# The first three tokens of a segment's convolution in a hybrid recurrent layer: computed once per head from the border tokens instead of once per segment from kept products

## The chip, the cores and the metric

The kernel runs on the 8 cores of one Trainium2 chip, one prompt sequence and one eighth of the sample sequences on each core, with no exchange between cores. Each core has five engines with instruction streams of their own: PE (matmul), DVE (vector), ACT (scalar functions), POOL (elementwise work and DMA issue) and SP (DMA issue). They run in the order in which the program is written and meet only through semaphores. The metric is the device time of the slowest core, in microseconds (us).

## The reference

One layer. The input is normalised and projected to several streams. The part that the change touches is the branch of the gated delta rule, with 8 heads of 128 channels for each of q, k and v:

```python
def causal_depthwise_conv(x, buf, w):
    T = x.shape[1]
    xp = jnp.concatenate([buf.astype(x.dtype), x], axis=1)
    y = sum(xp[:, i:i + T] * w[i].astype(x.dtype) for i in range(CONV_W))
    return y, xp[:, xp.shape[1] - (CONV_W - 1):]

z = jnp.einsum('btd,de->bte', u, w_in)
qkv, gdn_conv_new = causal_depthwise_conv(gdn_qkv, gdn_conv_buf, gdn_conv_w)
qkv = jax.nn.silu(qkv).astype(jnp.float32)
q, k, v = jnp.split(qkv, [GDN_KEY_W, 2 * GDN_KEY_W], axis=-1)
q = l2_normalize(q.reshape(B, T, GDN_HEADS, GDN_DK)) * (GDN_DK ** -0.5)
k = l2_normalize(k.reshape(B, T, GDN_HEADS, GDN_DK))
```

CONV_W is 4: an output token is a weighted sum of the projected values of its own token and of the three before it. With q, k and v, a decay g and a factor beta, a chunked recurrence with a triangular inverse follows, then a norm, a gate and two projections. A second branch (RG-LRU) has a convolution of the same width and a scan. The prompt has 2048 tokens a core; the last three projected values of q, k and v are an output too.

## The kernel before

**Units and steps.** After a setup phase (to about 108 us) comes a loop of 36 steps, to about 930 us, then the merge phase with the output projections. A unit is one head and 512 tokens: 8 heads times 4 segments, and two sample units (16 and 33), which makes 34. Unit 0 is head 0, segment 1; unit 8 is head 2, segment 1. Step t takes unit t through projection and convolution, unit t-1 through the triangular inverse, and unit t-2 through the recurrence, while the RG-LRU runs three units ahead. The order of each engine's work within a step is a list of calls in `pe_program`, `act_program`, `dve_program` and `pool_program`; each call is for a unit and does nothing where it has none.

**The convolution.** The projection of one of q, k, v for 512 tokens is eight matmuls into one of two PSUM banks that take turns (`pe_z0`, `pe_z1`, L575 and L582). ACT writes the product with the last tap to the tile `cv` (`act_tap`, L1128); DVE adds the three others, each shifted by one token (`dve_conv`, L1613); ACT takes SiLU of `cv` (`act_silu`), which gives kq or vf. A bank holds only its own segment. The first three tokens of segments 2 to 4 lack the products of the segment before. So DVE copies the last three columns of the bank to `zc` when it is done with it (L1619), and this copy is also what gives the bank back to PE; POOL makes the missing partial sums `fx` from them in the next step (`pool_fx`, L2033 to L2039, five instructions); and DVE adds `fx` to columns 0 to 2 (L1609) ahead of the first long tap. In segment 4 the copy goes to the output stage `stg_gc` instead.

**What is behind it.** From the SiLU of k POOL makes squares (`pool_sqk`, L2064), PE sums them, and DVE makes from the sums a factor `nbr` (`dve_rk`, L1663). POOL forms `gB` from it and a decay matrix (L2131), DVE `p0` from `gB` (L1687), and POOL `y1` from `p0` (L2140). PE transposes y1 (`pe_nT`, L718), DVE makes `nA` (L1708), and the six rounds of the inverse begin (PE L732 and L741, DVE L1714, ACT L1252). In a step POOL's order is: dsub (L2113), laa, dmsk (L2120), fx, kg (L2093), lb, out, sqk, lfx, kd (L2103), lig (L2189), weight loads, gB, lout, a weight cast, qt, lbx, y1. The dd of dsub and dmsk goes to ACT's exponential (L1246). DVE runs the scan of the RG-LRU (L1851) right behind `nbr`.

## Time and profile before

| what | us |
|---|---|
| median of 3 runs (lowest to highest) | 1333.23 (1333.11 to 1382.45) |
| the profiled execution, its own time | 1331.56 |
| its span on the slowest core, core 3 | 1329.7 |
| spans of the 8 cores | 1318.5 to 1329.7 |
| busy over the span: PE / DVE / ACT / POOL | 1054.9 / 876.3 / 845.9 / 759.1 |
| convolution taps on DVE (L1613), 288 | 213.1 |
| small corrections on DVE (L1609), 72 | 15.3 |
| copies to zc (L1619), 72 | 10.7 |

Busy time is the sum of instruction durations of one engine; on DVE one instruction begins shortly before the one ahead of it ends, so what an instruction costs its engine is the distance from its start to the next one's. "Idle before" is the time that an engine stood still ahead of an instruction, and the name behind the arrow is what ended it; where a timeline shows none, the engine came straight from the instruction before. Times within the loop are from the start of the span.

### The profile page before, as it was taken

What the parts mean: (1) busy time and instruction counts of PE and PEld (TensorE: products, weight loads), DVE (VectorE), ACT (ScalarE), POOL (GpSimd) and SP (SyncE); (2) the same over time, 40 slices, a digit from 0 to 9 for tenths busy, and PEclk for the clock granted to TensorE, in tenths of its full rate; (3) what the DMA queues carried; (4) which work ended last, traced back from release to release, by engine and by line L of the source; (5) the groups of instructions that cost most, each with busy time, mean ns of one, the idle gap of its engine ahead of it and who ended that gap; (6) DMA issues with size and microseconds to landing.
All of it is one profiled execution on the core that took longest, in us unless ns stands there. A gap on an engine that the chain in (4) does not pass through costs nothing.

```text
span 1329.7 us, 28629 instructions; the slowest of 8 cores (1318.5 to 1329.7 us)
## 1 busy us (share of the span) xinstructions
PE 1054.9 (79%) x7379; PEld 605.7 (46%) x7379; DVE 876.3 (66%) x1814; ACT 845.9 (64%) x1616; POOL 759.1 (57%) x945
## 2 busy tenths in 40 slices
PE   2556878788787777878878887776767999999994
PEld 2342445445444444535444454444543544445572
DVE  3664889999999978898898988985151332222221
ACT  3753788888888878778778877776201124445463
POOL 3233677868877787887788788664230122223332
PEclk9767999999999989999999999887568999999997
DMA  9601251542624443455264432535346641313222
...
DMA packets 90187, 118.15 MB, mean 89 GB/s; under 512 B 8521, under 2 KB 62921, under 8 KB 88754
## 3 DMA queue, kind: packets, MB, share of 16 engines
...
## 4 chain that ended last, share of the span: by engine, by line
PE 46%; issue 16%; DVE 13%; ACT 11%; POOL 8%; DMA 4%; DVEq 1%; POOLq 1%; ACTq 0%; SPq 0%
PE ps L983 18%; PE ps L575 5%; PE ps L1003 4%; PE ps L582 4%; DVE s_cv L1613 4%; DVE s_rw L1714 2%; DMA s_xt<-xp 2%; PE ps L914 2%; PE ps L732 2%; PE ps L741 2%; ACT L1292 2%; ACT s_yT L1252 2%; DMA s_gx<-go_scratch 1%; ACT s_rs L1292 1%; ACT s_cv L1128 1%
## 5 line engine op out<-in xcount | busy, mean ns | idle before, releaser
L1613 DVE SCALAR_TENSOR_TENSOR s_cv<-ps,s_vecs,s_cv 128x509 f32<-128x509 f32 (+2 forms) x288 | 213.1, 740 | 19.9 <-ACT s_cv L1128 17.2
L575 PE MATMUL ps<-s_xn,s_gw 128*128 128x512 bf16 x512 | 143.6, 406 | 38.9 <-DVE s_zc L1619 22.4
L1714 DVE TENSOR_TENSOR s_rw<-ps,s_p2I 128x512 bf16<-128x512 f32 x196 | 134.1, 684 | 35.1 <-PE ps L732 34.4
L1252 ACT CAST s_yT<-ps 128x512 bf16<-128x512 f32 x192 | 111.8, 582 | 51.7 <-PE ps L741 51.1
L582 PE MATMUL ps<-s_xn,s_gw 128*128 128x512 bf16 x512 | 139.3, 397 | 1.8 <-ACT s_wT L1268 1.3
L983 PE MATMUL ps<-s_xn,s_mw 128*128 128x512 bf16 (+2 forms) x640 | 126.4, 351 | 12.7 <-DMA s_mw<-mw_scratch 12.7
L1901 DVE SCALAR_TENSOR_TENSOR s_ms<-s_ms,ps 128x512 f32<-128x512 f32 (+2 forms) x80 | 47.6, 607 | 133.1 <-PE ps L983 124.1
L2285 POOL TENSOR_TENSOR s_mgd<-s_ms 128x512 bf16<-128x512 f32 (+2 forms) x40 | 44.0, 1104 | 133.3 <-DVE s_ms L1901 133.3
L2296 POOL TENSOR_TENSOR s_yt<-s_yt,s_xr 128x1024 f32<-128x1024 f32 x17 | 40.0, 2355 | 113.2 <-DVE s_yt L1916 113.2
L732 PE MATMUL ps<-s_nA,s_yT 128*128 128x128 bf16 x768 | 75.7, 222 | 32.4 <-ACT s_yT L1252 29.5
L1442 ACT ACTIVATE s_ms<-ps 128x512 f32<-128x512 f32 (+2 forms) x80 | 40.2, 533 | 95.9 <-PE ps L983 95.7
L1916 DVE SCALAR_TENSOR_TENSOR s_yt<-s_yt,s_ssD,s_npb 128x1024 f32<-128x1024 f32 x17 | 22.6, 1328 | 112.6 <-ACT s_ssD L1072 112.6
L983 PEld LDWEIGHTS ps<-s_xn,s_mw 128*128 128x128 bf16 x640 | 63.1, 99 | 69.8 <-issue 16.6
L1128 ACT ACTIVATE s_cv<-ps,s_vecs 128x509 f32<-128x509 f32 (+1 forms) x96 | 65.8, 687 | 43.6 <-PE ps L582 43.2
L741 PE MATMUL ps<-s_yT,s_rw 128*128 128x128 bf16 x768 | 77.0, 225 | 11.2 <-DVE s_rw L1714 10.7
L732 PEld LDWEIGHTS ps<-s_nA,s_yT 128*128 128x128 bf16 x768 | 53.6, 99 | 70.2 <-issue 47.9
L609 PE MATMUL ps<-s_xn,s_lw 128*128 128x512 bf16 x256 | 69.8, 397 | 15.8 <-ACT s_lsg L1422 15.4
L575 PEld LDWEIGHTS ps<-s_xn,s_gw 128*128 128x128 bf16 x512 | 45.3, 102 | 81.3 <-issue 52.3
L1810 DVE SCALAR_TENSOR_TENSOR s_xc<-ps,s_vecs,s_xc 128x509 f32<-128x509 f32 (+2 forms) x96 | 71.3, 743 | 3.6
L1455 ACT COPY s_yt<-ps 128x512 f32<-128x512 f32 x34 | 19.8, 586 | 83.8 <-PE ps L1003 83.8
L2093 POOL TENSOR_TENSOR s_kg<-s_k,s_egc 128x512 bf16<-128x512 bf16 x34 | 35.6, 1048 | 61.4 <-ACT s_k L1236 61.4
L983 PE MATMUL ps<-s_lx,s_mw 128*128 128x512 bf16 (+2 forms) x320 | 66.9, 353 | 2.5 <-DMA s_gx<-go_scratch 2.5
...
## 6 DMA issues: line engine op xcount, KB each, us to landing
...
```

The lines of the kernel that those rows point to most:

```text
L575: e.matmul(self.bank(b), lhsT=self.gw[h % 2][j][:, k, :], rhs=self.xn[:, k, s * 512:s * 512 + 512], start=(k == 0), stop=False)
L582: ins = e.matmul(self.bank(self.z_bank[(j, q)]), lhsT=self.gw[h % 2][j][:, k, :], rhs=self.xn[:, k, s * 512:s * 512 + 512], start=False, s ...
L609: e.matmul(self.bank(b), lhsT=self.lw[g % 2][j][:, k, :], rhs=self.xn[:, k, s * 512:s * 512 + 512], start=(k == 0), stop=False)
L732: ins = e.matmul(self.bank(3)[:, c * 128:(c + 1) * 128], lhsT=y[:, c, :], rhs=nA[:, c, :], start=True, stop=True)
L741: ins = e.matmul(self.bank(3)[:, c * 128:(c + 1) * 128], lhsT=self.rw[0][:, c, :], rhs=y[:, c, :], start=True, stop=True)
L983: ins = e.matmul(self.bank(b)[:, 0:n], lhsT=self.mw[c][:, j, k, :], rhs=x, start=(k == 0), stop=(k == KC - 1))
L1003: ins = e.matmul(self.bank(b), lhsT=self.mgd[s % 2][:, k, o * 128:(o + 1) * 128], rhs=self.wout16[:, k, hf * 512:(hf + 1) * 512], start=(k ...
L1128: e.activation(out=self.cv[j][0][:, a:512], in_=self.bank(self.z_bank[(j, q)])[:, a:512], func=AF.Identity, scale=self.vecs[:, blk:blk + 1 ...
L1252: e.copy(out=self.pick(self.yT, self.yTS, q)[:], in_=self.bank(3).rearrange(G3, t=128)).then_inc(*self.y_ok.up((q, k)))
L1613: ins = e.scalar_tensor_tensor(out=out[:, sh:512], in0=z[:, 0:512 - sh], scalar=w, in1=out[:, sh:512], op0=ALU.mult, op1=ALU.add)
L1714: e.tensor_tensor(out=self.rw[0][:], in0=self.bank(3).rearrange(G3, t=128), in1=self.p2I[:].unsqueeze(1).broadcast_to([128, 4, 128]), op=A ...
L1810: ins = e.scalar_tensor_tensor(out=xc[:, sh:512], in0=z[:, 0:512 - sh], scalar=wc(i), in1=xc[:, sh:512], op0=ALU.mult, op1=ALU.add)
```

## The change

The border products are recomputed instead of kept. Once per head, in the step of its first segment, PE multiplies the weights of q, k and v with the six tokens around each of the three borders between segments (24 matmuls of 18 columns into bank 2, `pe_zh`), DVE copies the 54 columns to SBUF (`dve_zh`), and POOL forms all nine three-token results per head at once, with all four taps (`pool_fo`, seven instructions on 3x3x3 elements). In segments 2 to 4 POOL copies three columns of that into `cv`: for q and k at the head of the step, for v behind lfx (`pool_fx`). The long taps of DVE leave out columns 0 to 2 there, DVE's small corrections and the copies to `zc` are gone, the last tap itself gives the bank back, and SiLU waits for POOL's copy as well. The three tiles `cv` become one, and `nbr` and `rr` share a tile.

```diff
@@ pe_program @@
             self.pe_z1(e, t, 0)
             self.pe_ls(e, lru(t - 1))
+            self.pe_zh(e, t)
             self.pe_U(e, t - 2, 1)
@@ pe_z0 @@
-        b, before = self.pe_z_take((j, q), (self.sil_ok[3] if j == 3 else self.zc_ok[j], q))
+        b, before = self.pe_z_take((j, q), (self.sil_ok[3] if j == 3 else self.cv_ok[j], q))
@@ new @@
+    def pe_zh(self, e, q):
...
+        if self.m_rel:
+            e.wait_ge(self.m_rel[0].s, self.m_rel[0][self.m_rel[1]])
+        self.m_rel = (self.zh_ok, h)
+        e.wait_ge(self.d_gw[h % 2].s, self.d_gw[h % 2][(h, 3)])
+        for j in range(3):
+            for k in range(KC):
+                x = self.xn[:, k, 509:2045].rearrange("p (b t) -> p b t", t=512)[:, :, 0:6]
+                ins = e.matmul(self.bank(2)[:, 18 * j:18 * j + 18], lhsT=self.gw[h % 2][j][:, k, :], rhs=x, start=(k == 0), stop=(k == KC - 1))
+        ins.then_inc(*self.ph_ok.up(h))
@@ act_silu @@
             e.wait_ge(self.cv_ok[j].s, self.cv_ok[j][q])
+            if head_seg(q)[1]:
+                e.wait_ge(self.fx_ok.s, self.fx_ok[(q, 0)])
@@ dve_program @@
             self.dve_vn(e, t - 2, 1)
+            self.dve_zh(e, t)
             self.dve_conv(e, t, 0, 0)
@@ dve_conv @@
             e.wait_ge(self.tap_ok[j].s, self.tap_ok[j][q])
-            if s:
-                e.wait_ge(self.fx_ok.s, self.fx_ok[q])
-                w3 = V_GCW + 3 * 24 + 8 * j + h
-                t.of(e.scalar_tensor_tensor(out=out[:, 0:3], in0=z[:, 0:3], scalar=self.vecs[:, w3:w3 + 1], in1=self.fx[:, j, :],
-                                            op0=ALU.mult, op1=ALU.add))
...
+        if i == 2 and s == 3:
+            e.tensor_copy(out=self.stg_gc[:, 8 * j + h, :], in_=z[:, 509:512])
+        a = 3 if s else sh
+        ins = e.scalar_tensor_tensor(out=out[:, a:512], in0=z[:, a - sh:512 - sh], scalar=w, in1=out[:, a:512], op0=ALU.mult, op1=ALU.add)
...
-        dst = self.stg_gc[:, 8 * j + h, :] if s == 3 else self.zc[:, j, :]
-        e.tensor_copy(out=dst, in_=z[:, 509:512]).then_inc(*self.zc_ok[j].up(q))
@@ new @@
+    def dve_zh(self, e, q):
...
+        e.wait_ge(self.ph_ok.s, self.ph_ok[h])
+        e.tensor_copy(out=self.zh, in_=self.bank(2)[:, 0:54].rearrange("p (j i) -> p j i", i=18)).then_inc(*self.zh_ok.up(h))
@@ pool_program @@
         for t in range(NSLOT):
+            self.pool_fx(e, t, 0)
             self.pool_dsub(e, t)
...
             self.pool_dmsk(e, t)
-            self.pool_fx(e, t)
             self.pool_kg(e, t - 1)
...
             self.pool_lfx(e, lru(t))
+            self.pool_fx(e, t, 1)
+            self.pool_fo(e, t)
             self.pool_kd(e, t - 1)
@@ new, and pool_fx @@
+    def pool_fo(self, e, q):
...
+        e.wait_ge(self.zh_ok.s, self.zh_ok[h])
+        v = t.of(e.tensor_tensor(out=f, in0=z(0), in1=w(0), op=ALU.mult))
+        for i in range(1, 4):
+            u = t.of(e.tensor_tensor(out=ft, in0=z(i), in1=w(i), op=ALU.mult))
+            e.wait_ge(t.s, max(u, v))
+            ins = e.tensor_tensor(out=f, in0=f, in1=ft, op=ALU.add)
+            if i < 3:
+                v = t.of(ins)
+                e.wait_ge(t.s, v)
+        ins.then_inc(*self.fo_ok.up(h))
+    def pool_fx(self, e, q, v):
...
+        for c in ((2,) if v else (0, 1)):
+            e.wait_ge(self.sil_ok[c].s, self.sil_ok[c][b])
+        e.wait_ge(self.fo_ok.s, self.fo_ok[h])
+        e.tensor_copy(out=self.cv[:, j, 0:3], in_=self.fo[:, j, 3 * s - 3:3 * s]).then_inc(*self.fx_ok.up((q, v)))
```

Two places of POOL's order. First the step of a first segment (unit 8), from the end of lfx to y1 before, and to gB now; `s_edge` is the tile that holds the 54 columns and the results of pool_fo.

```order
L2051 TENSOR_TENSOR s_fxl<-s_fxl,s_fxlt 128x2
L2053 TENSOR_TENSOR s_fxl<-s_fxl,s_fxlt 128x1
L2103 TENSOR_TENSOR s_kd<-s_k_0,s_kdc 128x512
L2189 TENSOR_SCALAR s_li<-s_li 128x512
L2131 TENSOR_TENSOR s_gB<-s_gI,s_nbr 128x512
L2250 TENSOR_TENSOR s_lo<-s_lh,s_lsg 128x512
L2261 DMA mw_scratch<-winr 128x1024
L2084 TENSOR_TENSOR s_qt<-s_kqP,s_Er 128x512
L2206 TENSOR_TENSOR s_lb<-s_li,s_xc 128x512
L2140 AFFINE_SELECT s_yT<-s_p_0 128x512
```

```order
L2099 TENSOR_TENSOR s_fxl<-s_fxl,s_fxlt 128x1
L2066 TENSOR_TENSOR s_edge<-s_edge,s_vecs 128x3x9
L2068 TENSOR_TENSOR s_edge<-s_edge,s_vecs 128x3x9
L2070 TENSOR_TENSOR s_edge<-s_edge 128x3x9
L2068 TENSOR_TENSOR s_edge<-s_edge,s_vecs 128x3x9
L2070 TENSOR_TENSOR s_edge<-s_edge 128x3x9
L2068 TENSOR_TENSOR s_edge<-s_edge,s_vecs 128x3x9
L2070 TENSOR_TENSOR s_edge<-s_edge 128x3x9
L2149 TENSOR_TENSOR s_kd<-s_k_0,s_kdc 128x512
L2235 TENSOR_SCALAR s_li<-s_li 128x512
L2177 TENSOR_TENSOR s_gB<-s_gI,s_few 128x512
```

Seven small instructions now stand between lfx and kd; what follows gB is as before. Second, the head of the step of a second segment (unit 9), from y1 of unit 8 to kg, before and now.

```order
L2140 AFFINE_SELECT s_yT<-s_p_0 128x512
L2113 TENSOR_TENSOR s_dd<-s_Gr,s_gcum 128x512
L2196 TENSOR_TENSOR s_lm<-s_la 128x512
L2120 TENSOR_TENSOR s_dd<-s_dd,s_maskn 128x512
L2033 TENSOR_TENSOR s_fx<-s_zc,s_vecs 128x9
L2034 TENSOR_TENSOR s_fxt<-s_zc,s_vecs 128x3x2
L2035 TENSOR_TENSOR s_fxt<-s_zc,s_vecs 128x3
L2037 TENSOR_TENSOR s_fx<-s_fx,s_fxt 128x3x2
L2039 TENSOR_TENSOR s_fx<-s_fx,s_fxt 128x3
L2093 TENSOR_TENSOR s_kg<-s_k_0,s_egc 128x512
```

```order
L2186 AFFINE_SELECT s_yT<-s_p_0 128x512
L2085 COPY s_cv<-s_edge 128x2x3
L2159 TENSOR_TENSOR s_dd<-s_Gr,s_gcum 128x512
L2242 TENSOR_TENSOR s_lm<-s_la 128x512
L2166 TENSOR_TENSOR s_dd<-s_dd,s_maskn 128x512
L2139 TENSOR_TENSOR s_kg<-s_k_0,s_egc 128x512
```

The five instructions ahead of kg are gone, and one copy stands ahead of dsub.

## Rows read from the trace of the kernel before

Units 8, 9 and 10 are the first, second and third segment of the third head.

**Rows 1.** Stretches: window, length, busy PE, PEld, DVE, ACT, POOL, clock, DMA share, GB/s
```profile
108.00:930.00 822.00, 647.48 (x5127) 376.12 (x5127) 718.06 (x1515) 652.24 (x1267) 622.96 (x812) 0.96 0.42 71
```

**Rows 2.** Waits on POOL, 190 to 930 us: total us, times, longest
```profile
POOL s_kg L2093 <- ACT s_k L1236: 52.5, 30, 4.8
...
POOL s_gB L2131 <- DVE s_nbr L1663: 18.2, 13, 2.5
```

**Rows 3.** Line L718 (transpose of y1), 190 to 930 us: idle before it, us and times
```profile
  POOL s_yT L2140: 15.6, 22
```

**Rows 4.** POOL timeline, unit 8 (first segment): start us, us, instruction, idle before
```profile
299.01 1.04 POOL L2064 TENSOR_TENSOR s_sqk<-s_kqP 128x512 bf16<-128x512 bf16 x1 [1.28 <-ACT s_kqP L1145]
...
301.57 1.05 POOL L2103 TENSOR_TENSOR s_kd<-s_k,s_kdc 128x512 bf16<-128x512 bf16 x1
...
303.18 1.94 POOL L2131 TENSOR_TENSOR s_gB<-s_gI,s_nbr 128x512 f32<-128x512 f32 x1
...
309.27 0.63 POOL L2140 TENSOR_SCALAR_AFFINE_SELECT s_yT<-s_p 128x512 bf16<-128x512 bf16 x1
```

**Rows 5.** PE and DVE timelines at the end of unit 8
```profile
310.05 0.38 PE L718 MATMUL ps<-s_idb,s_yT 128*128 128x128 bf16 x4 [0.52 <-POOL s_yT L2140]
...
310.54 0.69 DVE L1708 TENSOR_TENSOR s_nA<-ps,s_m2I 128x512 bf16<-128x512 f32 x1 [0.35 <-PE ps L718]
```

**Rows 6.** POOL timeline, units 9 and 10 (second and third segment)
```profile
321.03 1.04 POOL L2064 TENSOR_TENSOR s_sqk<-s_kqP 128x512 bf16<-128x512 bf16 x1 [1.24 <-ACT s_kqP L1145]
...
326.22 2.05 POOL L2131 TENSOR_TENSOR s_gB<-s_gI,s_nbr 128x512 f32<-128x512 f32 x1 [2.52 <-DVE s_nbr L1663]
...
332.40 0.63 POOL L2140 TENSOR_SCALAR_AFFINE_SELECT s_yT<-s_p 128x512 bf16<-128x512 bf16 x1
...
343.95 1.04 POOL L2064 TENSOR_TENSOR s_sqk<-s_kqP 128x512 bf16<-128x512 bf16 x1 [1.24 <-ACT s_kqP L1145]
...
351.50 1.10 POOL L2131 TENSOR_TENSOR s_gB<-s_gI,s_nbr 128x512 f32<-128x512 f32 x1
```

**Rows 7.** DVE timeline: the scans of units 8 and 9
```profile
302.56 1.72 DVE L1851 TENSOR_TENSOR_SCAN s_lh<-s_la,s_lh,s_lb 128x512 f32<-128x512 f32 x1
...
326.15 1.29 DVE L1851 TENSOR_TENSOR_SCAN s_lh<-s_la,s_lh,s_lb 128x512 f32<-128x512 f32 x1
```

**Rows 8.** POOL timeline: the small instructions of the correction
```profile
313.66 0.21 POOL L2037 TENSOR_TENSOR s_fx<-s_fx,s_fxt 128x6 f32<-128x6 f32 x1
314.01 0.20 POOL L2039 TENSOR_TENSOR s_fx<-s_fx,s_fxt 128x3 f32<-128x3 f32 x1
```

**Rows 9.** POOL groups by line and form: count, busy us, mean ns, idle before
```profile
L2033 POOL TENSOR_TENSOR s_fx<-s_zc,s_vecs 128x9 f32<-128x9 f32 x24 | 4.8, 199 | 0.0
...
L2245 POOL COPY s_stg_lh<-s_lh 128x1 f32<-128x1 f32 x8 | 1.7, 212 | 0.0
...
L2227 POOL TENSOR_TENSOR s_lb<-s_lb,s_lm 128x64 f32<-128x64 f32 x2 | 0.7, 350 | 0.3
```

**Rows 10.** DVE timeline, unit 9: the two dropped kinds, each with its successor
```profile
316.19 0.22 DVE L1609 SCALAR_TENSOR_TENSOR s_cv<-ps,s_vecs,s_fx 128x3 f32<-128x3 f32 x1
316.33 0.74 DVE L1613 SCALAR_TENSOR_TENSOR s_cv<-ps,s_vecs,s_cv 128x509 f32<-128x509 f32 x1
...
319.26 0.14 DVE L1619 COPY s_zc<-ps 128x3 f32<-128x3 f32 x1
319.33 0.67 DVE L1714 TENSOR_TENSOR s_rw<-ps,s_p2I 128x512 bf16<-128x512 f32 x1
```

**Rows 11.** POOL mask and ACT exponential of unit 9
```profile
311.89 1.15 POOL L2120 TENSOR_TENSOR s_dd<-s_dd,s_maskn 128x512 f32<-128x512 f32 x1
...
313.38 0.63 ACT L1246 ACTIVATE s_gI<-s_dd 128x512 f32<-128x512 f32 x1
```

**Rows 12.** PE timeline: eight matmuls of 16 columns, and a wait in unit 9
```profile
80.11 0.41 PE L500 MATMUL ps<-s_wba,s_xn 128*128 128x16 bf16 x8
...
319.66 0.38 PE L575 MATMUL ps<-s_xn,s_gw 128*128 128x512 bf16 x1 [0.73 <-DVE s_zc L1619]
```

More of the change, by code:

```diff
@@ L230, in tensors @@
             self.Gr, self.Er = sb(p, "Gr", [128, 4, 128]), sb(p, "Er", [128, 4, 128])
-            self.cv = [ring(p, "cv%d_" % j, 1, [128, 512]) for j in range(3)]
-            self.zc, self.fx, self.fxt = sb(p, "zc", [128, 3, 3]), sb(p, "fx", [128, 3, 3]), sb(p, "fxt", [128, 3, 3])
+            self.cv = sb(p, "cv", [128, 3, 512])
+            edge = sb(p, "edge", [128, 3, 36])
+            self.zh, self.fo, self.fot = edge[:, :, 0:18], edge[:, :, 18:27], edge[:, :, 27:36]
             self.cvS = sb(p, "cvS", [128, 128])
@@ L238, in tensors @@
             self.t1, self.nk = ring(p, "t1_", NB["t1"], [128, 4]), ring(p, "nk", NB["nk"], [128, 4])
-            self.rr, self.nbr = ring(p, "rr", 1, [128, 4]), ring(p, "nbr", NB["nbr"], [128, 4])
+            few = sb(p, "few", [128, 4, 4])
+            self.rr, self.nbr = [few[:, 3, :]], [few[:, i, :] for i in range(NB["nbr"])]
             self.k16, self.v2 = ring(p, "k16_", NB["k16"], [128, 4, 128], BF16), ring(p, "v2_", NB["v2"], [128, 4, 128], BF16)
@@ L584, in pe_z1 @@
         ins.then_inc(*self.z_ok[j].up(q))
+    def pe_zh(self, e, q):
+        if not prompt(q) or head_seg(q)[1]:
+            return
+        h = head_seg(q)[0]
+        if self.m_rel:
[7 more added lines that the diff above has]
+        ins.then_inc(*self.ph_ok.up(h))
     def pe_zs(self, e, q):
@@ L1127, in act_tap @@
         a = 3 if s else 0
-        e.activation(out=self.cv[j][0][:, a:512], in_=self.bank(self.z_bank[(j, q)])[:, a:512], func=AF.Identity, scale=self.vecs[:, blk:blk + 1]).then_inc(
+        e.activation(out=self.cv[:, j, a:512], in_=self.bank(self.z_bank[(j, q)])[:, a:512], func=AF.Identity, scale=self.vecs[:, blk:blk + 1]).then_inc(
             *self.tap_ok[j].up(q))
@@ L2027, in pool_fx @@
+    def pool_fx(self, e, q, v):
         if not prompt(q) or head_seg(q)[1] == 0:
             return
-        t, h, b = self.pool_step, head_seg(q)[0], back(q, 1)
-        w = lambda i, n: self.vecs[:, V_GCW + 24 * i:V_GCW + 24 * i + 24].rearrange("p (j e) -> p j e", e=8)[:, :, h:h + 1].broadcast_to([128, 3, n])
-        for j in range(3):
-            e.wait_ge(self.zc_ok[j].s, self.zc_ok[j][b])
-        e.tensor_tensor(out=self.fx[:], in0=self.zc[:], in1=w(0, 3), op=ALU.mult)
-        e.tensor_tensor(out=self.fxt[:, :, 0:2], in0=self.zc[:, :, 1:3], in1=w(1, 2), op=ALU.mult)
@@ L2035, in pool_fx @@
-        v = t.of(e.tensor_tensor(out=self.fxt[:, :, 2:3], in0=self.zc[:, :, 2:3], in1=w(2, 1), op=ALU.mult))
-        e.wait_ge(t.s, v)
-        v = t.of(e.tensor_tensor(out=self.fx[:, :, 0:2], in0=self.fx[:, :, 0:2], in1=self.fxt[:, :, 0:2], op=ALU.add))
-        e.wait_ge(t.s, v)
-        e.tensor_tensor(out=self.fx[:, :, 0:1], in0=self.fx[:, :, 0:1], in1=self.fxt[:, :, 2:3], op=ALU.add).then_inc(*self.fx_ok.up(q))
+        h, s = head_seg(q)
+        b, j = back(q, 1), slice(2, 3) if v else slice(0, 2)
```

28 lines of the change are left out of this document (20 added, 8 removed).

## The prediction

> **What bounds the kernel now.** I read the stretches first: in the loop, 108 to 930 us, DVE is busy 718 of 822 us, PE 647, ACT 652, POOL 623 [rows 1]. DVE is the fullest engine, and the change takes instructions from it, so the next question is whether DVE is what ends each unit. I answer that from POOL, PE and DVE timelines of four neighbouring units (8 is a head's first segment, 9 its second, 10 its third, 11 its fourth).
>
> Take the stretch from POOL's sqk to POOL's y1 of the same unit, and from there to the next sqk. In unit 8 sqk starts at 299.01 and y1 at 309.27: 10.26 us [rows 4]. From that y1 to the sqk of unit 9, at 321.03, are 11.76 us; from the y1 of unit 9, 332.40, to the sqk of unit 10, 343.95, are 11.55 us [rows 4, 6]. The second stretch hardly varies, so a unit's length is set by what lies between sqk and y1. The y1 releases a transpose on PE, which waited 0.52 us for it, and nA on DVE waits 0.35 us for that transpose [rows 5]. PE sat idle for y1 in 22 cases from 190 us on [rows 3]. Both engines work in a fixed order, so whatever delays y1 delays everything behind it.
>
> What sets y1 differs by segment. In unit 8 no idle time is shown before kd, gB or y1: POOL is working without a break [rows 4]. In unit 9 POOL waits 2.52 us for DVE's nbr before gB [rows 6], and such waits come 13 times, 18.2 us in all [rows 2]: there DVE ends last. In unit 10 POOL issues weight loads and gB shows no wait [rows 6]: POOL again.
>
> **A price that changes with its place.** The gB of unit 8 takes 1.94 us and begins inside DVE's scan of 302.56 to 304.28; that of unit 10 takes 1.10 [rows 4, 6, 7]. The gB of unit 9 starts with its scan and takes 2.05. So POOL loses some 0.84 us in unit 8 to the scan, and whatever POOL instruction lies under the scan would lose it instead.
>
> **The change, part by part.**
>
> *Removed on DVE.* In segments 2 to 4 the three small corrections: each 0.22 us long, but the next instruction starts 0.14 us after it [rows 10]. In segments 1 to 3 the three copies of the border products: 0.07 us each from start to start [rows 10]. The fourth segment's copy stays and moves one place forward. That is 0.63 us of DVE in segments 2 and 3, 0.42 in segment 4, 0.21 in segment 1.
> Only what lies between y1 and the nbr of the next unit can shorten a unit, and only where POOL waits for nbr. There lie two corrections and two copies (q and k), 0.42 us; those of v lie ahead of nA, which waits anyway [rows 5]. Part of it meets PE waits behind a released bank [rows 12], so I take 0.35 us for segment 2 and, with only the corrections gone, 0.25 for segment 4: 8 x 0.35 + 8 x 0.25 = **4.8 us gained**. The upper bound is all of it in the three later segments, 8 x (0.63 + 0.63 + 0.42) = 13.4 us; the lower bound is none, if POOL's own work ends last there too.
>
> *Removed on POOL.* Five small instructions a unit in segments 2 to 4, two of them behind a wait: 5 x 0.2 + 2 x 0.14 = 1.3 us [rows 8, 9]. They stand ahead of kg, and POOL then waits for ACT's k: 52.5 us over 30 units, some 1.7 us each [rows 2]. **Nothing gained**; this wait grows. If that cover were gone it would be 24 x 1.3 = 31 us.
>
> *Added on POOL, once a head, between sqk and kd.* Seven instructions on 27 elements a partition. The 9-element one takes 0.199 us, a 64-element one 0.350 [rows 9], so I take 0.25. Where one waits for the one before, 0.14 us lie between the end at 313.87 and the start at 314.01 [rows 8]; five of the seven do. 7 x 0.25 + 5 x 0.14 = 2.45 us, and overlaps of starts bring it to 2.4. Bounds: 2.0 with every one at 0.20, 3.15 with every one at 0.35.
> In unit 8 they would run from 301.6 to 304, under the scan; gB then starts behind it and falls to the 1.10 us of unit 10, which gives back 0.84. What the seven lose to the scan lies between nothing and its 1.29 us [rows 7]; I take 1.0, since gB of unit 9 lost 0.95 to the whole of one. So y1 comes 2.4 - 0.84 + 1.0 = 2.55 us later. Bounds: 2.0 - 0.84 = 1.2, and 3.15 - 0.84 + 1.29 = 3.6. Nothing covers it, as POOL has no idle time there and PE waits for y1 [rows 4, 5]. The first head I leave out, since the pipeline is still filling there, so it counts seven times: 17.9 us, less 0.5 where PE is late by itself: **17.4 us lost** (8 to 25).
> Behind these seven are queued kd, li, gB, lo, a weight cast, qt, lb and y1. Their other readers come later: kd and lb in the next step; p0 on DVE needs gB and will stand 0.6 us, ahead of an nA that stands longer.
> By the rule of the Trainium skill (SBUF: State Buffer, section "SBUF: two separate sides") a DVE instruction with two SBUF inputs and a GpSimd one that reads SBUF take the shared port pair by turns, the later one standing for the whole of the earlier. The scan has two such inputs. By that rule the seven would lose the full 1.29 us, and this term would be 7 x 2.85 - 0.5 = 19.4 us; that gB of unit 9 took 2.05 us against 1.10 speaks for most of it.
>
> *Added on POOL, twice a unit in segments 2 to 4.* A copy of 0.21 us [rows 9]. Ahead of kd it is covered in segments 2 and 4 by the wait for nbr; in segment 3 nothing covers it in six of eight heads: with its wait 0.24 x 6 = **1.4 us lost**. The one at the head of a step delays the mask, whose end at 313.04 stands 0.34 us ahead of ACT's exponential [rows 11]. That hides most of it; I take 0.05 x 24 = **1.2 us lost** (0 to 24 x 0.24 = 5.8).
>
> *Added on PE.* 24 matmuls of 18 columns a head. Eight of 16 columns take 0.41 us together [rows 12], so 24 take at most 1.2 and, one starting behind the other, more like 0.8. PE waits 0.73 us for a bank just behind that place, even in unit 9 where sixteen wider matmuls stand in it [rows 12]. The r on DVE behind it may come 0.3 us later, but in a first segment POOL ends last. **Nothing**; with that cover gone, 8 x 0.8 = 6.4 us.
>
> *Added on DVE.* One copy of 54 columns a head from PSUM, in the place of three 0.07 us copies: nothing. Banks come free one small copy earlier: it is in the 0.35 above.
>
> **Sum.** 17.4 + 1.4 + 1.2 - 4.8 = **15.2 us** lost. The profiled execution took 1331.56 us, with a span of 1329.7 on its slowest core; the median of the runs is 1333.23, 1.7 above. The sum makes 1346.8 of the first and 1348 of the second; I write 1347.
>
> **Rivals.**
> *A: the delay is absorbed, and the kernel is level or a little faster.* This needs slack behind y1 in first segments. For it: PE waited for y1 22 times in some 30 units, so in some it was late by itself [rows 3], and DVE is idle for 104 us of the loop [rows 1]. If the delay were absorbed by half and DVE's saving came through as taken, 8.7 + 2.6 - 4.8 = +6.5; if all of it vanished and half of the upper bound of DVE came through, -7: 1326 to 1340. Against it: the 11.76 and 11.55 us behind y1, alike after two different segments. It decides if POOL shows a wait of 2.5 us or more before gB in first segments.
> *B: slower by over 2%.* The seven instructions walk four dimensions, and no row has this shape. At 0.5 us each they take 4.2 us, y1 comes 4.65 us later, and 7 x 4.65 + 1.4 + 5.8 - 4.8 = +35: 1368. Each must cost over 0.42 us for the time to pass 1360. For it: only that the shape is unknown. Against it: the sum over three rows of two elements takes 0.21 us, hardly more than the one over nine elements [rows 8, 9].
> *C: DVE alone decides.* Then the whole saving less eight copies comes through, -12: 1321. The first segment's POOL without idle time speaks against it [rows 4].
> *D: the change does not do what it says*, for instance that the kept corrections still run: no; the instructions are gone from the order.
>
> **Chances.** Forecast (1340 to 1356) 0.60, A 0.22, B 0.07, C 0.06, something between the forecast and B 0.05. Two per cent, about what a measurement of this kernel tells from no change, is 27 us: 1306.6 to 1359.9. Faster than that 0.01, since even C stays inside; slower 0.09; within 0.90. The range takes in the lower bound of the POOL term with half the upper gain of DVE (8 + 1 - 7 = +2, and a little of A), and the upper bounds of POOL with little gain (25 + 1.4 + 5.8 - 4 = +28): 1329 to 1361.
>
> **What would show it.** First segments: sqk to y1 grows from 10.26 to about 12.8 us; gB takes 1.1 us; seven small POOL instructions take 3.4 us together, one of them stretched under the scan; PE's wait for y1 rises from 0.5 to about 3 us. The stretch behind y1 stays at 11.6. Second and fourth segments: POOL's wait for nbr shrinks by the 0.35 and 0.25. Wrong would be a y1 that comes later by less than 1 us, or a stretch behind it that shrinks.

## The result, and the profile after

| | before | after |
|---|---|---|
| median of 4 runs each | 1333.17 | 1354.24 (1352.39 to 1355.94) |
| ratio, 95% interval | | 1.0168 [1.0138, 1.0199] |
| profiled span, slowest core | 1329.7, core 3 | 1353.9, core 6 |

The change costs 21 us, where 15 were forecast. The two profiled executions lie 24.2 us apart: 19.6 of it in the 33 units between the sqk of unit 0 and that of unit 33 (798.2 before, 817.8 after), the rest outside the loop (5.2 more behind it, 0.6 less ahead of it). The stretch behind it took 413 to 421 us in the profiled executions of this document, with no order by kernel, and 410 to 419 on the eight cores of one execution of the kernel before. So the units are what has to be explained. In some runs, whatever the kernel, the cores of one die have a lower granted clock and the time is longer; ratios and their intervals leave those runs out.

First the POOL timeline of unit 8, the unit of [rows 4], after (start, duration, instruction, idle before):

```profile
299.70 1.04 POOL L2110 TENSOR_TENSOR s_sqk<-s_kqP 128x512 bf16<-128x512 bf16 x1 [1.28 <-ACT s_kqP L1166]
...
302.24 0.24 POOL L2066 TENSOR_TENSOR s_edge<-s_edge,s_vecs 128x27 f32<-128x27 f32 x1
302.44 0.24 POOL L2068 TENSOR_TENSOR s_edge<-s_edge,s_vecs 128x27 f32<-128x27 f32 x1
302.82 0.26 POOL L2070 TENSOR_TENSOR s_edge<-s_edge 128x27 f32<-128x27 f32 x1
303.23 0.23 POOL L2068 TENSOR_TENSOR s_edge<-s_edge,s_vecs 128x27 f32<-128x27 f32 x1
303.61 1.12 POOL L2070 TENSOR_TENSOR s_edge<-s_edge 128x27 f32<-128x27 f32 x1
304.87 0.24 POOL L2068 TENSOR_TENSOR s_edge<-s_edge,s_vecs 128x27 f32<-128x27 f32 x1
305.25 0.24 POOL L2070 TENSOR_TENSOR s_edge<-s_edge 128x27 f32<-128x27 f32 x1
305.44 1.05 POOL L2149 TENSOR_TENSOR s_kd<-s_k,s_kdc 128x512 bf16<-128x512 bf16 x1
...
307.05 1.03 POOL L2177 TENSOR_TENSOR s_gB<-s_gI,s_few 128x512 f32<-128x512 f32 x1
308.04 1.26 POOL L2296 TENSOR_TENSOR s_lo<-s_lh,s_lsg 128x512 bf16<-128x512 f32 x1
...
312.23 0.64 POOL L2186 TENSOR_SCALAR_AFFINE_SELECT s_yT<-s_p 128x512 bf16<-128x512 bf16 x1
```

The seven instructions (`s_edge`) take 3.2 us from 302.24 to the start of kd. Six cost 0.23 to 0.26 us each; the fifth, which meets DVE's scan (303.41 to 304.69), takes 1.12. gB, now behind the scan, takes 1.03 instead of 1.94. From sqk to y1 it is 12.53 us instead of 10.26.

The same distances over all units, in us, eight units to a segment:

| | sqk to y1 before | after | y1 to next sqk before | after |
|---|---|---|---|---|
| first segments | 84.6 | 100.3 | 98.5 | 104.0 |
| second | 88.7 | 85.6 | 105.4 | 105.6 |
| third | 102.6 | 102.2 | 103.4 | 104.1 |
| fourth | 94.8 | 95.2 | 96.3 | 96.6 |

(The sample unit in the loop adds 12.6 + 11.5 before, 12.7 + 11.5 after.) Two numbers stand out: 15.7 us in the first segments between sqk and y1, which was forecast, and **5.5 us behind y1 in the same units**, which was not. The sums of the other rows move by 3.1 us or less. The means over all eight cores of the same two executions agree: 84.3 to 100.2 and 98.2 to 103.6 in first segments, 794.0 to 816.6 for the loop.

What happens behind y1 begins ahead of it. PE, ACT and DVE timelines of unit 8 after:

```profile
307.14 0.38 PE L833 MATMUL ps<-s_osq,s_onesb 128*128 128x512 bf16 x1
310.30 1.86 PE L628 MATMUL ps<-s_xn,s_lw 128*128 128x512 bf16 x4 [2.78 <-ACT s_lsg L1445]
311.96 0.63 PE L751 MATMUL ps<-s_nA,s_yT 128*128 128x128 bf16 x4
312.39 1.46 PE L635 MATMUL ps<-s_xn,s_lw 128*128 128x512 bf16 x4
313.68 0.39 PE L737 MATMUL ps<-s_idb,s_yT 128*128 128x128 bf16 x4
...
309.45 0.60 ACT L1445 ACTIVATE s_lsg<-ps 128x512 f32<-128x512 f32 x1 [2.95 <-POOL s_lo L2296]
...
312.70 0.69 DVE L1743 TENSOR_TENSOR s_rw<-ps,s_p2I 128x512 bf16<-128x512 f32 x1 [3.17 <-PE ps L751]
```

Read it from POOL: lo, queued behind the seven, ends at 309.30. ACT's lsg (a factor of the RG-LRU output) may overwrite its tile only then; it has stood 2.95 us. PE's l0 (L628) needs the bank that lsg reads and has stood 2.78 us. When PE comes back, the four matmuls of L628 take 1.86 us. Before, the same group took 1.02 and its wait was 0.53:

```profile
307.42 1.02 PE L609 MATMUL ps<-s_xn,s_lw 128*128 128x512 bf16 x4 [0.53 <-ACT s_lsg L1422]
```

TensorE's granted clock in windows (last columns: clock, DMA share, GB/s) of after, one microsecond of work behind the idle time, the stretch ahead of y1 and the one from y1 to the next sqk; then the last of these before:

```profile
311.00:312.00 1.00, 1.00 (x4) 0.33 (x3) 0.00 (x0) 0.99 (x2) 1.00 (x2) 0.50 0.53 35
...
309.25:312.23 2.98, 1.93 (x7) 0.85 (x8) 0.28 (x1) 2.75 (x4) 2.96 (x4) 0.60 0.64 71
312.23:324.85 12.62, 10.33 (x93) 6.53 (x93) 11.43 (x22) 11.38 (x24) 7.50 (x10) 0.96 0.23 66
```

```profile
309.27:321.03 11.76, 9.36 (x88) 5.76 (x86) 11.06 (x25) 11.27 (x24) 8.25 (x13) 1.00 0.50 71
```

After the idle stretch PE's matmuls ran at half its full clock (0.50 granted, 1.2 instead of 2.4 GHz, in the row of 311 to 312 us), and the stretch behind y1 grew by 0.86 us. Five of the eight first segments do this: granted 0.96, 0.95, 0.85, 0.94 and 0.85 in units 8, 12, 17, 21 and 29, all 1.00 before. Their stretches grew by 0.86, 1.16, 0.88, 1.41 and 1.72: 6.0 us, and so more than the 5.5 of all eight. Of the other three, units 0 and 25 kept 1.00 and their length, and unit 4 was at a lower clock in both kernels (0.87 before, 0.97 after) and shrank by 0.45.

The other cores separate the late y1 from the clock. In unit 4 y1 is late on all eight; three cores kept the clock at 1.00 and took 11.73 us behind y1, as the undisturbed ones before (11.70), and the five at a lower clock took 12.53 on average. In unit 25 a fall cost nothing: 13.73 us on the four cores at 0.91 and on the four at 1.00.

The waits over the loop (190 to 950 us; total, times, longest) say the same of all units:

```profile
POOL s_kg L2139 <- ACT s_k L1259: 82.4, 30, 4.7
DVE s_rw L1743 <- PE ps L751: 57.8, 63, 4.1
...
ACT s_lsg L1445 <- POOL s_lo L2296: 41.1, 22, 4.5
...
PE ps L628 <- ACT s_lsg L1445: 36.9, 16, 4.4
...
POOL s_gB L2177 <- DVE s_few L1692: 14.5, 13, 2.0
...
PE ps L737 <- POOL s_yT L2186: 13.6, 16, 2.0
```

PE's wait for y1, forecast to rise, fell a little from the 15.6 us of [rows 3]: PE was already late at the lsg. That wait had been 13.7 us and the one of lsg for lo 19.2. POOL's wait for k grew by 24.3 us, from 58.1 in the same stretch (52.5 in the shorter one of [rows 2]) to 82.4, where some 31 us of work were removed ahead of it. The wait for nbr (now in the tile `s_few`) fell from 18.2 to 14.5.

### The profile page after: what moved, and what is told of

Its sections match the earlier page's. It is cut to its first block, busy times and chain, and to the rows that moved or that the text cites. A ratio compares the mean times of both kernels' runs of the same rounds, so it can differ in the third digit from the quotient of the medians.

```text
span 1353.9 us, 28809 instructions; the slowest of 8 cores (1339.0 to 1353.9 us)
## 1 busy us (share of the span) xinstructions
PE 1062.7 (78%) x7440; PEld 621.2 (46%) x7571; DVE 856.4 (63%) x1678; ACT 845.2 (62%) x1616; POOL 754.4 (56%) x929
## 4 chain that ended last, share of the span: by engine, by line
PE 44%; issue 16%; DVE 13%; ACT 11%; POOL 9%; DMA 4%; POOLq 1%; DVEq 0%; ACTq 0%; SPq 0%; another core or an unknown queue 0%
PE ps L1002 17%; PE ps L1022 4%; DVE s_cv L1635 4%; PE ps L579 3%; PE ps L586 3%; DVE s_rw L1743 2%; PE ps L933 2%; DMA s_xt<-xp 2%; PE ps L751 2%; PE ps L628 2%; ACT s_yT L1275 2%; PE ps L635 2%; PE ps L760 2%; POOL s_lo L2296 1%; ACT L1315 1%
## 5 line engine op out<-in xcount | busy, mean ns | idle before, releaser
L579 PE MATMUL ps<-s_xn,s_gw 128*128 128x512 bf16 x462 | 131.3, 402 | 37.5 <-DVE s_cv L1635 28.5
L586 PE MATMUL ps<-s_xn,s_gw 128*128 128x512 bf16 x489 | 135.0, 397 | 3.5 <-ACT s_wT L1291 1.6
L628 PE MATMUL ps<-s_xn,s_lw 128*128 128x512 bf16 x250 | 75.8, 431 | 41.1 <-ACT s_lsg L1445 40.1
L751 PE MATMUL ps<-s_nA,s_yT 128*128 128x128 bf16 x768 | 78.5, 228 | 31.7 <-ACT s_yT L1275 29.5
L1465 ACT ACTIVATE s_ms<-ps 128x512 f32<-128x512 f32 (+2 forms) x80 | 40.2, 534 | 98.2 <-PE ps L1002 98.0
L635 PE MATMUL ps<-s_xn,s_lw 128*128 128x512 bf16 x245 | 71.9, 418 | 0.9 <-issue 0.3
```

The source lines that it names most:

```text
L579: e.matmul(self.bank(b), lhsT=self.gw[h % 2][j][:, k, :], rhs=self.xn[:, k, s * 512:s * 512 + 512], start=(k == 0), stop=False)
L586: ins = e.matmul(self.bank(self.z_bank[(j, q)]), lhsT=self.gw[h % 2][j][:, k, :], rhs=self.xn[:, k, s * 512:s * 512 + 512], start=False, s ...
L628: e.matmul(self.bank(b), lhsT=self.lw[g % 2][j][:, k, :], rhs=self.xn[:, k, s * 512:s * 512 + 512], start=(k == 0), stop=False)
L635: ins = e.matmul(self.bank(self.z_bank[("l%d" % j, r)]), lhsT=self.lw[g % 2][j][:, k, :], rhs=self.xn[:, k, s * 512:s * 512 + 512], start= ...
L751: ins = e.matmul(self.bank(3)[:, c * 128:(c + 1) * 128], lhsT=y[:, c, :], rhs=nA[:, c, :], start=True, stop=True)
```

## The experiments

Medians and ratios are against runs of the kernel before on the same chip (1331.0, 1331.7 and 1330.5 us in the three groups). The changed kernel has no runs in these groups, so what an experiment gives back of the 21 us is told from two ratios. "First segments 84.6/98.5" gives, as in the table above, the sum from sqk to y1 and the sum behind y1.

### The seven instructions beside kg

In the changed kernel, `pool_fo` and the first copy go where the old correction stood, ahead of kg.

```diff
-            self.pool_fx(e, t, 0)
             self.pool_dsub(e, t)
...
             self.pool_dmsk(e, t)
+            self.pool_fo(e, t - 1)
+            self.pool_fx(e, t, 0)
             self.pool_kg(e, t - 1)
...
             self.pool_fx(e, t, 1)
-            self.pool_fo(e, t)
             self.pool_kd(e, t - 1)
```

> The changed kernel with one move on POOL: the seven instructions of pool_fo and the copy for q and k run one step later, ahead of kg, where POOL stood idle for 1.8 to 4.7 us, instead of between lfx and kd. Theory 1 (the time is lost because pool_fo stands between sqk and y1, and between sqk and lo, in first segments): sqk to y1 in unit 8 falls back from 12.5 us to about 10.3, the stretch behind y1 to 11.7, and what is left is DVE's saving of some 5 us less 1.4 for the copy ahead of kd: 3 to 6 us faster than the kernel before, 1328 to 1330. Rival (the loss comes from the 24 matmuls on PE, from the later SiLU or from POOL's total work, wherever it stands): 1345 to 1354, as the changed kernel.

Measured: 1332.88 us, ratio 1.0011 [0.9998, 1.0024]. First segments 84.6/98.5, as before to the tenth. The POOL timeline of unit 8:

```profile
297.76 1.04 POOL L2110 TENSOR_TENSOR s_sqk<-s_kqP 128x512 bf16<-128x512 bf16 x1 [1.28 <-ACT s_kqP L1166]
...
300.32 1.05 POOL L2149 TENSOR_TENSOR s_kd<-s_k,s_kdc 128x512 bf16<-128x512 bf16 x1
...
301.93 1.94 POOL L2177 TENSOR_TENSOR s_gB<-s_gI,s_few 128x512 f32<-128x512 f32 x1
...
308.03 0.64 POOL L2186 TENSOR_SCALAR_AFFINE_SELECT s_yT<-s_p 128x512 bf16<-128x512 bf16 x1
```

10.27 us from sqk to y1, gB back at 1.94, and the 21 us are gone but for 1.5 (-0.3 to 3.2). The loss comes from the place of what was moved, since the same work costs next to nothing one wait earlier. The copy for q and k moved as well; that the seven instructions are what matters is shown by the next experiments, where that copy stays. DVE's saving is still in this kernel, and it shows no gain: that part of the expectation missed, and the last four experiments deal with it.

### The seven instructions behind lo

```diff
-            self.pool_fo(e, t)
...
             self.pool_lout(e, lru(t - 2))
+            self.pool_fo(e, t)
```

This keeps y1 late and gives lo back its time. It was to tell whether the growth behind y1 hangs on the late lo, in which case 1348 us was expected.

> The changed kernel with pool_fo moved behind lo, ahead of the weight cast: y1 is still late by the seven instructions, but lo is not. Theory 1a (besides y1, a late lo makes ACT's gate of the second branch and with it PE wait for a bank, which is the growth of the stretch from y1 to the next sqk, 11.76 to 12.62 us in unit 8): that stretch goes back to about 11.7 in first segments, ACT's wait for lo falls from 41 us to about 19, and the time falls by 5 to 6 us to about 1348; gB is back under the scan with 1.94 us and sqk to y1 stays at 12.3 to 12.7. Theory 1b (only y1 counts): no change, 1352 to 1355.

Measured: 1358.64, ratio 1.0244 [1.0192, 1.0296]; first segments 102.3/105.4. The time of lo was given back: lsg's wait for it fell from 41.1 to 23.9 us. But the stretch behind y1 grew all the same. PE in unit 8 here, and the window from y1 to the next sqk:

```profile
308.96 1.02 PE L628 MATMUL ps<-s_xn,s_lw 128*128 128x512 bf16 x4 [0.45 <-ACT s_lsg L1445]
...
314.21 0.38 PE L737 MATMUL ps<-s_idb,s_yT 128*128 128x128 bf16 x4 [3.14 <-POOL s_yT L2186]
314.43 0.49 PE L760 MATMUL ps<-s_yT,s_rw 128*128 128x128 bf16 x4
314.72 0.63 PE L696 MATMUL ps<-s_idb,s_kqP 128*128 128x128 bf16 x4
```

```profile
313.43:327.19 13.76, 11.91 (x88) 7.36 (x89) 10.18 (x21) 10.04 (x21) 7.51 (x10) 0.75 0.23 61
```

L628 is on time and at full speed (1.02 us); the idle time has moved to the transpose of y1, 3.14 us, and the clock falls just behind it (the transpose still takes 0.38 us, the next two groups 0.49 and 0.63 where they took 0.39 each in the changed kernel): 0.75 over the stretch, which takes 13.76 us. The theory that the late lo itself lengthens the units falls. What both kernels have in common is a PE that stood some 3 us in one piece, and slow matmuls behind it. Here gB gets no relief either (1.94), and this is the slower place of the two, above both times that were expected. The seven take 2.34 us here, away from the scan (first and last of them):

```profile
307.94 0.23 POOL L2066 TENSOR_TENSOR s_edge<-s_edge,s_vecs 128x27 f32<-128x27 f32 x1
...
310.04 0.24 POOL L2070 TENSOR_TENSOR s_edge<-s_edge 128x27 f32<-128x27 f32 x1
```

### One of the seven

`pool_fo` keeps only its first product; three of the four taps of the border tokens are left out.

```diff
-        v = t.of(e.tensor_tensor(out=f, in0=z(0), in1=w(0), op=ALU.mult))
-        for i in range(1, 4):
...
+        ins = e.tensor_tensor(out=f, in0=z(0), in1=w(0), op=ALU.mult)
```

> The changed kernel with only the first of the seven instructions of pool_fo, so the corrections of the border tokens lack three of the four taps. It measures what the other six cost in their place. Theory 1: 1354 less seven times 2.0 to 2.1 us less the 6 us of the stretch behind y1: 1333 to 1336. Rival (pool_fo is not the cause): above 1345.

Measured: 1332.95, ratio 1.0022 [1.0009, 1.0035]; first segments 86.1/97.4. One instruction costs 0.2 us a unit between sqk and y1. With the six others gone, 2.9 us of the 21 are left (1.2 to 4.7).

### The seven added to the kernel before

Only the seven, on unused data, at the place that the change gives them; everything of DVE, PE and the old correction is as before, but for `nbr` and `rr` in one tile, which makes the room.

```diff
             self.pool_lfx(e, lru(t))
+            self.pool_fo(e, t)
             self.pool_kd(e, t - 1)
```

> The kernel before with nothing but the seven instructions of pool_fo added, in the place where the changed kernel has them, on data that nothing reads (and nbr and rr in one tile, which makes the room). It measures pool_fo alone, with all of the old corrections kept. Theory 1: sqk to y1 grows by 2.0 to 2.4 us in seven first segments and the stretch behind it by some 0.9: 1333 + 7 x 3.1 = 1352 to 1358. If it is 1340 or less, pool_fo alone is not what cost the 21 us.

Measured: 1349.27, ratio 1.0140 [1.0125, 1.0155]; first segments 100.3/102.3. This is the POOL term by itself, with what follows from it: 18.3 us, less than the 1352 to 1358 that was expected. This run also holds a close test of the clock. Its units 8 and 12 are both first segments, y1 is late by the same time in both (12.59 and 12.58 us behind sqk), and PE stood for lsg alike:

```profile
310.14 1.86 PE L612 MATMUL ps<-s_xn,s_lw 128*128 128x512 bf16 x4 [2.94 <-ACT s_lsg L1425]
...
406.61 1.02 PE L612 MATMUL ps<-s_xn,s_lw 128*128 128x512 bf16 x4 [2.83 <-ACT s_lsg L1425]
```

```profile
408.53:420.23 11.70, 9.30 (x88) 5.87 (x88) 10.98 (x26) 11.32 (x24) 8.25 (x13) 1.00 0.32 69
311.97:324.96 12.99, 10.90 (x95) 6.59 (x92) 11.54 (x25) 11.39 (x24) 8.25 (x13) 0.94 0.23 64
```

The second row and the first window are of unit 12. There the clock stayed at 1.00 (four matmuls in 1.02 us) and the stretch behind y1 is 11.70 us, as in the kernel before (11.69). In unit 8 it fell (four in 1.86) and the stretch is 12.99. Across the eight cores unit 12 took 11.70 us on the two that kept the clock at 1.00 and 12.44 to 12.82 on the six that did not. So a late y1 alone does not lengthen what is behind it; the lower clock does, by up to 1.3 us. An idle time of nearly 3 us does not bring it about every time.

### PE kept busy

In seven steps, those of the first-segment units 8, 12, 21, 25 and 29 and of the sample units 16 and 33, the first matmul of the norm sum is repeated eleven times into its own bank, which the last writing overwrites. The steps of the first segments 0, 4 and 17 are left as they were.

```diff
+        for k in range(11 if head_seg(q)[1] == 2 and q > 2 else 0):
+            e.matmul(self.bank(2), lhsT=self.onesb[:], rhs=self.sqq[pidx(q) % len(self.sqq)][:], start=True, stop=True)
         e.matmul(self.bank(2), lhsT=self.onesb[:], rhs=self.sqq[pidx(q) % len(self.sqq)][:], start=True, stop=False)
```

> The changed kernel with eleven more matmuls of 512 columns on PE in each first-segment step but the first, ahead of the place where PE then stood idle for 2.8 us; their result is overwritten. Theory C (the stretch from y1 to the next sqk grew in first segments because PE's granted clock falls to its lower level after that idle time): with PE busy there the clock stays at 1.00, the stretches of units 8, 12, 17, 21 and 29 go back to 11.7 to 12.7 us, and the kernel gets faster although it does more: 1354 - 5 = 1348 to 1350. Theory 1a (the late lo holds ACT and PE in itself): no change or slower, 1354 to 1358.

Measured: 1348.11, ratio 1.0123 [1.0101, 1.0145], against 1.0168 in the changed kernel: some 6 us less, give or take 5, with 77 matmuls more. The next experiment, which fills nothing, comes out only some 1 us above this, so the time alone does not settle the cause; the units do. First segments 100.4/98.5: the first number is that of the changed kernel, the second that of the kernel before. PE in unit 8, and the window behind y1:

```profile
305.16 2.54 PE L833 MATMUL ps<-s_sqq,s_onesb 128*128 128x512 bf16 x11
...
308.71 1.02 PE L628 MATMUL ps<-s_xn,s_lw 128*128 128x512 bf16 x4 [0.58 <-ACT s_lsg L1447]
```

```profile
310.48:322.31 11.83, 9.44 (x88) 5.77 (x87) 11.00 (x22) 11.37 (x24) 7.49 (x9) 1.00 0.33 68
```

The repeated matmuls fill the time in which PE stood, lsg and lo are as late as ever (42.4 us of waiting), and the stretch is back at 11.83 with the clock at 1.00. The five filled first segments take 62.0 us behind y1 in the kernel before, 67.2 in the changed one and 62.4 here. Unit 17, which was not filled, stays long and at a low clock:

```profile
527.99:541.46 13.47, 11.28 (x80) 6.73 (x78) 10.13 (x18) 10.77 (x25) 8.49 (x11) 0.78 0.37 62
```

That the sum of all eight is 98.5 as before is in part chance: unit 17 stayed at 13.47 us, and unit 4, not filled either, kept its clock and took 11.73. Nor does the filling always help. Units 8 and 12 have 1.00 on all eight cores (below 1.00 on all eight in the changed kernel), but unit 21 is lower on five of the cores and unit 29 on seven; the five filled units come to 64.0 us in the mean of the cores, with 62.2 before and 67.0 in the changed kernel. With the clock at 1.00 the stretch is within 0.5 us of its old length, however late y1 and lo are. So the 5.5 us are the price of TensorE's lower clock, and not of any further wait. The Trainium skill (TensorE: Matmul & The Clock Gate, Part 1) says that the array's clock is gated to half after idleness and names the two rates, 1.2 and 2.4 GHz. By that rule an engine that is merely late pays a second time, and the 1.86 us against 1.02 for the same four matmuls agree with it. Idleness in one long piece is not the only way to a fall here: units 4 and 6 of the kernel before fell to 0.87, and PE's longest wait in the 5 us ahead was 0.78 and 0.86 us.

### Three border matmuls instead of 24

One of the eight parts of each sum is computed; the other seven are left out.

```diff
-            for k in range(KC):
+            for k in (0,):
...
-                ins = e.matmul(self.bank(2)[:, 18 * j:18 * j + 18], lhsT=self.gw[h % 2][j][:, k, :], rhs=x, start=(k == 0), stop=(k == KC - 1))
+                ins = e.matmul(self.bank(2)[:, 18 * j:18 * j + 18], lhsT=self.gw[h % 2][j][:, k, :], rhs=x, start=True, stop=True)
```

> The changed kernel with 3 in place of 24 matmuls of 18 columns a head, so the border products are those of one eighth of the channels. My forecast put these matmuls at nothing: 1353 to 1355, within 1 us of the changed kernel. Rival (they cost their 0.8 us a head where they stand): 1348.

Measured: ratio 1.0132 [1.0110, 1.0153], from runs of 1348.75 and 1349.18 us (the median of all four is 1382.11). That misses the 1353 to 1355 expected and lies at the rival's 1348. The loop took 815.5 us against 817.8 in the changed kernel. The two ratios differ by 5 us, give or take 5, so this left the 21 matmuls anywhere between nothing and 10 us. The last experiment closes that.

### kd beside kg, in both kernels

kd can be formed as soon as k is there. The first kernel has the order of the first experiment, moves the copy for v ahead of sqk, and puts kd right behind kg; the second is the kernel before with kd's move alone.

```diff
             self.pool_kg(e, t - 1)
+            self.pool_kd(e, t - 1)
...
-            self.pool_kd(e, t - 1)
```

> The version with pool_fo and the copy for q and k ahead of kg, with two more moves on POOL: the copy for v ahead of sqk, and kd from behind sqk to right behind kg. Theory L (DVE's saving did not come because DVE's instructions with two SBUF inputs stand until POOL's kd ends, in fourth segments until 0.15 us behind it): with kd gone from there the products of the sample convolution fall to 0.34 us, nbr comes 0.7 to 1 us earlier in fourth segments, and where POOL ends last, in first and third segments, sqk to y1 shrinks by kd's 1.05 us (10.3 to 9.2 in unit 8, 12.9 to 11.7 in unit 10). 16 x 1.05 + 1.5 + 8 x 0.5 = some 20 us less than the kernel before, 1310 to 1316. Rival (what leaves one stretch lengthens the other, since POOL or the lock is only hit elsewhere): within 5 us of 1331.

> The kernel before with nothing but kd moved from behind sqk to right behind kg. Beside the run with kd at kg it says what the border products are worth once nothing of POOL's order stands in their way. If kd is what kept DVE's saving from coming through, this one gains its 16 x 1.05 us, 1333 - 16 = 1315 to 1319, and the other is 3 to 6 us faster still; if they are level, DVE's saving is worth nothing on these paths either.

Measured: 1319.72, ratio 0.9908 [0.9893, 0.9924], and 1320.21, ratio 0.9921 [0.9899, 0.9943]. **Both beat the kernel before, and with it the changed one**, by 11 to 12 us at the median. The move takes 1.05 us out of each of 32 units, 34 us, and the stretches from sqk to y1 sum to 364.8 and 362.4 us instead of 383.2: there DVE becomes the later one more often (POOL waits 23.1 and 24.0 us for nbr, 18.2 before), and li, which now comes sooner behind sqk, waits 6.7 and 5.6 us for ACT (0.8 before). The stretches behind y1 then take back 8 to 10 us (423.4 and 425.1 against 415.0); in unit 8 of the second kernel the granted clock is 0.87 and the stretch 13.31 us. Both expectations had too little of that, 1310 to 1316 for the first kernel and 1315 to 1319 for the second.

The two differ by 0.0013, some 2 us, with an uncertainty of nearly 4: the whole change at its best place, DVE's saving included, brings nothing that can be told from zero, and not the 3 to 6 us that were expected. A gain of some us is not excluded; in the mean of the eight cores the loop took 782.9 us in the first kernel and 786.0 in the second.

In unit 9 of the first of the two, DVE still ends last, as the wait of gB shows, so the saving had its chance there:

```profile
320.43 1.04 POOL L2110 TENSOR_TENSOR s_sqk<-s_kqP 128x512 bf16<-128x512 bf16 x1 [0.29 <-ACT s_kqP L1166]
...
324.85 2.05 POOL L2177 TENSOR_TENSOR s_gB<-s_gI,s_few 128x512 f32<-128x512 f32 x1 [1.94 <-DVE s_few L1692]
```

### The corrections of DVE left out

The kernel before without its 72 small corrections: the first three tokens of segments 2 to 4 lack the products of the segment before. POOL's part, all waits and all copies stay.

```diff
                 e.wait_ge(self.fx_ok.s, self.fx_ok[q])
-                w3 = V_GCW + 3 * 24 + 8 * j + h
-                t.of(e.scalar_tensor_tensor(out=out[:, 0:3], in0=z[:, 0:3], scalar=self.vecs[:, w3:w3 + 1], in1=self.fx[:, j, :],
-                                            op0=ALU.mult, op1=ALU.add))
```

> The kernel before, with the 72 small corrections of DVE left out (the first three tokens of segments 2 to 4 then lack the products of the segment before); POOL still forms fx, DVE still waits for it, copies and banks are as before. It tells what the largest part of DVE's saving is worth with nothing added anywhere. 1a, the saving is given back (each 0.14 us saved becomes as much standing for the POOL instruction that holds the products back, or is slack elsewhere): 0 to 2 us faster, a ratio of 0.9985 to 1. 1b, the saving is worth what the prediction took for it, and something that the change adds elsewhere (the 24 matmuls or the copies) hid it in the experiment with the seven instructions at kg: 3 to 5 us faster for the corrections alone, a ratio of 0.996 to 0.998.

Measured: 1328.98 against 1330.49, ratio 0.9987 [0.9978, 0.9996]: 1.7 us faster, between 0.5 and 2.9. That is what the first theory expected. In the prediction's 4.8 us the corrections stood for 3.9 (two thirds of 8 x 0.35, and 8 x 0.25), so they are worth some half of it or less (at the interval's end, three quarters).

### The first experiment with three border matmuls

```diff
@@ against the first experiment @@
-            for k in range(KC):
+            for k in (0,):
```

> The changed kernel with the seven instructions and the first copy beside kg, as in the first experiment (1332.9), and 3 matmuls a head instead of 24 (one of the eight parts of each sum; the other seven are left out). Nothing of POOL's sum stands in the way here, so a cost of the matmuls shows by itself. 3a, the matmuls cost nothing, as forecast: 1331 to 1333.5. 3b, they cost what an earlier comparison left open, up to 5 us: 1328 to 1330. If both this one and the one without corrections are 3 us faster, the matmuls ate DVE's saving.

Measured: 1333.01, ratio 1.0017 [1.0008, 1.0026], against 1.0011 with all 24. Leaving out 21 of the 24 gains nothing (0.8 us the wrong way, give or take 2), so the matmuls cost at most 1.3 us and did not hide DVE's gain. The two kernels also agree that the change, with its seven instructions out of the way, brings no gain on the kernel before: they are slower by 1.5 us (-0.3 to 3.2) and 2.3 (1.1 to 3.5).

## Why the prediction was right and where it failed

**The mechanism of the largest term was right: POOL ends last in first segments, and seven instructions between sqk and y1 are paid in full.** Forecast 2.55 us a unit and 17.4 in all; measured 15.7 over the eight first segments between sqk and y1, and 2.27 in unit 8. The first head's unit did not grow (8.90 and 8.86), as forecast. An instruction costs 0.24 us and not 0.25, the semaphore gap is 0.14 as taken from [rows 8], and the loss to the scan is 1.12 - 0.24 = 0.88 us where 1.0 was taken. gB's relief is 0.91, forecast 0.84. The rule of the Trainium skill on the port pair that DVE and GpSimd share (SBUF: State Buffer, section "SBUF: two separate sides"), weighed in the prediction, bears out in kind: one POOL instruction stood for nearly the whole scan and gB did not. Its full 1.29 us is the limit for an instruction that starts with the scan; this one started 0.20 us behind it.

**The step that failed: "The stretch behind y1 stays at 11.6."** The prediction rested on the 11.76 and 11.55 us of two units [rows 4, 6], both at a granted clock of 1.00. It had asked who reads what is queued behind the seven ("Their other readers come later") and named kd, lb and p0, but not lo, whose reader is ACT's lsg and behind it PE. Following that path would have given the standing PE. It would not have given the price by itself, for the delay is the same 2.3 us whichever wait it ends in; the price is the clock: 5.5 us in the first segments, shown by adding work to PE and by the cores that kept their clock. The trace of before had the warning: its units 4 and 6, with a granted clock of 0.87, took 12.99 and 13.08 us from y1 to sqk.

**A second miss: DVE's saving of 4.8 us.** In the changed kernel it is -3.1 in second segments (forecast -2.8) and +0.4 in fourth ones (forecast -2.0); and with the seven out of the way the change shows no gain. Two rows show where such a saving goes. In unit 11, a fourth segment, the third product of the sample convolution, before and after:

```profile
371.55 0.88 DVE L1639 SCALAR_TENSOR_TENSOR s_cvS<-s_zpS,s_vecs,s_cvS 128x128 f32<-128x128 f32 x1
...
371.24 1.05 POOL L2103 TENSOR_TENSOR s_kd<-s_k,s_kdc 128x512 bf16<-128x512 bf16 x1
```

```profile
374.50 1.06 DVE L1668 SCALAR_TENSOR_TENSOR s_cvS<-s_zpS,s_vecs,s_cvS 128x128 f32<-128x128 f32 x1
...
374.37 1.05 POOL L2149 TENSOR_TENSOR s_kd<-s_k,s_kdc 128x512 bf16<-128x512 bf16 x1
```

The same instruction takes 0.35 us where nothing is in its way. Both times it starts while kd runs and ends 0.14 us behind kd's end (372.43 and 372.29; 375.56 and 375.42). DVE came to it 0.18 us earlier, counted from kd's start, and stood 0.18 us longer. POOL's wait for nbr is then 1.06 us before and 1.05 after: nothing arrives. In unit 9 the second product came early enough to be done ahead of kd (0.98 us before, 0.40 after), and this unit, with units 26 and 30, is 1.0 to 1.1 us shorter from sqk to y1, which is all of the -3.1. The other cores show the same step: unit 9 is shorter by 1.06 to 1.08 us on all eight, unit 26 on four of them and unit 30 on two, and on the rest these two differ by under 0.1. So the saving did not come in at 0.35 a unit; it is mostly nothing and sometimes a whole collision. The forecast for second segments was met by another mechanism than the one it gave. The 1.7 us of the corrections alone are in line with this. What takes the rest, when the seven are out of the way, is open: the two copies on POOL, SiLU's wait for them, DVE's copy of the 54 columns and the merged tiles remain, and no run separates them.

**Smaller steps.** Removed on POOL, nothing: right, the wait for k grew. The 24 matmuls, nothing: right. A copy ahead of kd in third segments, 1.4 lost, and the one at the head of the step, 1.2 lost: third segments changed by -0.4 between sqk and y1 and +0.8 behind it, so the two terms are smaller than was taken, or were met by DVE's saving; the runs do not separate them. Nor is the 0.8 clearly theirs: units 23 and 27 grew by 1.0 us each at a granted clock of 0.91 and 0.88 (1.00 before), and units 2 and 6 shrank by 0.4 and 1.3. PE's wait for y1 "rises from 0.5 to about 3 us": wrong, PE waits for lsg instead, and reaches the transpose without a wait.

**The sum.** Forecast 17.4 + 1.4 + 1.2 - 4.8 = 15.2. The profiles give 15.7 + 5.5 in first segments, -2.9 in second, +0.4 in third, +0.7 in fourth ones and +0.2 in the sample unit: the 19.6 of the loop; the median moved by 21. Without the 5.5 the rest is 14.1, near the forecast, but with the misses of both signs named above in it. That 1354 still fell within 1340 to 1356, 2 us from its upper end, is in part luck: the room there was meant for POOL's upper bounds and not for a slower PE. The bounds as the prediction adds them up make 1329 to 1361, which is wider than that range.

Rival A (absorbed) decided by a wait of 2.5 us or more ahead of gB in first segments; there is none. Rival B needed over 0.42 us for each of the seven (0.34 with all the terms that it takes itself); away from the scan each takes 0.24. Rival C (DVE alone decides, 12 us faster) is excluded by the result, and the corrections' 1.7 us say the same.
